# A decoder trunk on eight cores: one more chunk ahead of the lead in each feed-forward step, VectorE steps alternated, and the first stage by weight column

## The diff under test

In the feed-forward step, TensorE does chunk fg of pair 2, first half, before the lead, and its second half after it; pair 10 is no longer split by halves. ScalarE issues a tiny Ln and the root of the second half before it drains fg of pair 1. VectorE alternates the gate's and the value's taps, and does the product of a pair within the next one. ScalarE's write into F now waits for the GELU of two pairs before. In the first pass, the first two weight blocks are laid out by column and loaded in four pieces each, at fixed arrivals of x; x is issued from two queues, ahead of the constants; the projection goes through (column, half) in FIRST_ORDER, without a lead.

```diff
@@ -63,6 +63,9 @@
     K, n = Wc.shape
     return np.ascontiguousarray(Wc.reshape(K // 128, 128, n).transpose(1, 0, 2).reshape(128, (K // 128) * n))
 
+def by_columns(blk):
+    return blk.reshape(128, 8, 4, 128).transpose(0, 2, 1, 3).reshape(128, 4096)
+
 def prep_layer_stream(inp, l):
     out = np.empty((128, FL), np.float32)
 
...
@@ -76,8 +79,8 @@
     wx = np.concatenate([kblock(inp["w_conv_out"][l], r(1024)),
                          inp["w_pool_grp"][l].transpose(1, 0, 2).reshape(128, 1024)], axis=1)
     put("wx", wx)
-    put("agl0", kblock(w_in, r(0, 512)))
-    put("agl1", kblock(w_in, r(512, 1024)))
+    put("agl0", by_columns(kblock(w_in, r(0, 512))))
+    put("agl1", by_columns(kblock(w_in, r(512, 1024))))
     put("upb", kblock(w_in, r(1024, 1536)))
     for j in range(4):
         cols = np.concatenate([r(1536 + 256 * j, 1536 + 256 * (j + 1)), r(2560 + 256 * j, 2560 + 256 * (j + 1))])
...
@@ -221,9 +224,11 @@
         "p_set", "p_halo"]
 DMA_SEMS = ["vec", "mask", "tap", "wx", "mem0", "mem1"]
 DMA_SEMS += ["ring%d" % k for k in range(NSLOT)]
+DMA_SEMS += ["agl%d_%d" % (k, c) for k in range(2) for c in range(4)]
 DMA_SEMS += ["cv%d" % g for g in range(NG)] + ["ac%d" % g for g in range(NG)]
 DMA_SEMS += ["%s%d_%d" % (n, c, s) for n in ("xt", "xld", "out") for c in range(8) for s in range(2)]
 
+FIRST_ORDER = ((0, 0), (1, 0), (0, 1), (1, 1), (2, 0), (2, 1), (3, 0), (3, 1))
 GROUPS = ((0, 4), (4, 4), (8, 3))
 
 
...
@@ -274,6 +279,7 @@
         MASKt = sb("MASK", 256, BF16)
         INVC = sb("INVC", 16, F32)
         EPSB = sb("EPS", 1, F32)
+        LNB = sb("LNB", 1, F32)
         F = [sb("F%d" % k, 1040, F32) for k in range(4)]
         GBt = sb("GB", 8 * T, BF16)
         SQ = [sb("SQ%d" % k, ST, BF16) for k in range(4)]
...
@@ -408,7 +414,8 @@
 
             def landed(i, name):
                 m = blk_no[i, name]
-                w.wait_ge("ring%d" % (m % NSLOT), 16 * (m // NSLOT + 1))
+                if m >= 2:
+                    w.wait_ge("ring%d" % (m % NSLOT), 16 * (m // NSLOT + (m % NSLOT >= 2)))
                 return RING(m)
 
             def used_up(i, name, *event):
...
@@ -451,8 +458,10 @@
                 def item(k, s):
                     kind, c = items[k]
                     blk = landed(i, "agl0" if kind == "a" else "agl1")
+                    if i == 0:
+                        w.wait_ge("agl%d_%d" % (kind == "gl", c), 16)
                     ps = claim((kind, i, c, s), ("glu" if kind == "a" else "sig", i, c, s))
-                    from_h(n, ps, blk, 512, c * 128, s).then_inc(sems[done("g_mix", kind, i, c, s)], 1)
+                    from_h(n, ps, blk, 128, c * 1024, s).then_inc(sems[done("g_mix", kind, i, c, s)], 1)
 
                 def lead(s):
                     blks = [landed(i, "agl0"), landed(i, "agl1")]
...
@@ -460,24 +469,28 @@
                     for kc in range(8):
                         w.wait_ge(*at("H", n, s, kc))
                         for ps, (kind, c) in zip(pss, items[:4]):
-                            ins = mm(ps[:], blks[kind == "gl"][:, kc * 512 + c * 128:kc * 512 + (c + 1) * 128], H(kc, s), kc == 0, kc == 7)
+                            ins = mm(ps[:], blks[kind == "gl"][:, c * 1024 + kc * 128:c * 1024 + (kc + 1) * 128], H(kc, s), kc == 0, kc == 7)
                             if kc == 7:
                                 ins.then_inc(sems[done("g_mix", kind, i, c, s)], 1)
 
                 if i == 0:
                     w.wait_ge(*at("set"))
                     unit_sums(0, 0, range(8))
-                    lead(0)
-                    unit_sums(0, 1, range(8))
-                for k in range(4 if i == 0 else 0, 8):
-                    item(k, 0)
-                    if k == 0 and l == 0:
-                        unit_sums(u, 1, (6, 7))
-                    if k == 1:
-                        norm_sum(n, 1)
-                lead(1)
-                for k in range(4, 8):
-                    item(k, 1)
+                    for c, s in FIRST_ORDER:
+                        item(2 * c, s)
+                        item(2 * c + 1, s)
+                        if (c, s) == (0, 0):
+                            unit_sums(0, 1, range(8))
+                else:
+                    for k in range(8):
+                        item(k, 0)
+                        if k == 0 and l == 0:
+                            unit_sums(u, 1, (6, 7))
+                        if k == 1:
+                            norm_sum(n, 1)
+                    lead(1)
+                    for k in range(4, 8):
+                        item(k, 1)
                 used_up(i, "agl0", "a", i, 3, 1)
                 used_up(i, "agl1", "gl", i, 3, 1)
 
...
@@ -700,7 +713,7 @@
                                 ins.then_inc(sems[done("g_ffn", kind, i, p, s)], 1)
 
                 def pair(p):
-                    if p in (10, 21):
+                    if p == 21:
                         for s in range(2):
                             chunk("fg", p, s)
                             chunk("fv", p, s)
...
@@ -717,6 +730,7 @@
                 chunk("fg", 1, 0)
                 norm_sum(n, 1)
                 chunk("fv", 1, 0)
+                chunk("fg", 2, 0)
                 heads = (("fg", 0), ("fv", 0), ("fg", 1), ("fv", 1))
                 blks = {"fg": landed(i, "g0_0"), "fv": landed(i, "v0_0")}
                 pss = [claim((kind, i, p, 1), ("fc", kind, i, p, 1)) for kind, p in heads]
...
@@ -726,14 +740,16 @@
                         ins = mm(ps[:], blks[kind][:, kc * 512 + p * 128:kc * 512 + (p + 1) * 128], H(kc, 1), kc == 0, kc == 7)
                         if kc == 7:
                             ins.then_inc(sems[done("g_ffn", kind, i, p, 1)], 1)
-                for p in range(2, 15):
+                chunk("fg", 2, 1)
+                both("fv", 2)
+                for p in range(3, 15):
                     pair(p)
                 for oc in range(8):
                     blk = landed(i, "d0_%d" % (oc // 2))
                     pss = [claim(("d0", i, oc, s), ("xadd", "d0", i, oc, s)) for s in range(2)]
                     for kc in range(11):
                         for s in range(2):
-                            w.wait_ge(*at("act", i, kc, s if kc == 10 else 1))
+                            w.wait_ge(*at("act", i, kc, 1))
                             col = kc * 256 + oc % 2 * 128
                             ins = mm(pss[s][:], blk[:, col:col + 128], half(ACTV[pair_slot(kc)], s), kc == 0, kc == 10)
                             if kc == 10:
...
@@ -795,6 +811,10 @@
                 w.wait_ge(*at(*ln_event))
                 act(out, out, AF.Exp, scale=-0.5).then_inc(sems[done("a_norm", *event)], 1)
 
+            def ready_ln():
+                w.wait_ge(*at("set"))
+                act(LNB[:], EPSB[:], AF.Ln, bias=EPSB[:], scale=1.0)
+
             def norm_rstd(n, s):
                 w.wait_ge(*at("nsum", n, s))
                 rstd(RS(s), psum("nsum", n, s)[:], ("nln", n, s), ("rs", n, s))
...
@@ -827,24 +847,23 @@
                     act(half(GB(c), s), psum("gl", i, c, s)[:], AF.Sigmoid, scale=1.0).then_inc(sems[done("a_mix", "sig", i, c, s)], 1)
 
                 if i == 0:
+                    for c in range(1, 8, 2):
+                        h.dma_start(out=XT[0][c], in_=xT[0, c * 128:(c + 1) * 128, 0:ST]).then_inc(sems["xt%d_0" % c], 16)
                     unit_squares(0, 0, range(8))
                     unit_rstd(0, 0)
-                    unit_squares(0, 1, (0, 1))
                     sig(0, 0)
-                    unit_squares(0, 1, (2, 3, 4, 5))
-                    sig(1, 0)
-                    unit_squares(0, 1, (6, 7))
+                    unit_squares(0, 1, range(8))
                     unit_rstd(0, 1)
-                    sig(2, 0)
-                    sig(3, 0)
+                    for c, s in FIRST_ORDER[1:]:
+                        sig(c, s)
                 else:
                     if l == 0:
                         unit_rstd(u, 1)
                     norm_rstd(n, 1)
                     for c in range(4):
                         sig(c, 0)
-                for c in range(4):
-                    sig(c, 1)
+                    for c in range(4):
+                        sig(c, 1)
 
                 def up(g):
                     for s in range(2):
...
@@ -1012,6 +1031,8 @@
                     ps = psum("fg", i, p, s)
                     w.wait_ge(*at("fg", i, p, s))
                     act(UB[2 * (p % 2)][:, 2 + s * ST:2 + (s + 1) * ST], ps[:], AF.Copy, scale=1.0).then_inc(sems[done("a_ffn", "fgc", i, p, s)], 1)
+                    if p >= 2:
+                        w.wait_ge(*at("gelu", i, p - 2, 1))
                     act(fb, ps[:], AF.Identity, scale=vcol(lb + 80 + p * 3 + 2)).then_inc(sems[done("a_ffn", "fc", "fg", i, p, s)], 1)
 
                 def val(p, s):
...
@@ -1052,8 +1073,9 @@
                 halo(1)
                 gate(0, 0)
                 val(0, 0)
+                ready_ln()
```

(65 more changed lines are left out.)

## What the kernel has to compute

```python
for l in range(2):                                   # x: (16, 2048, 1024)
    h = rms_norm(x, mix_norm_g[l])
    a, gl, u_pool, g_conv, g_pool = split(h @ w_in[l])      # 512, 512, 512, 1024, 1024
    yc = causal_dwconv(a * sigmoid(gl), conv_dw_w[l]) + conv_dw_b[l]    # 31 taps
    yc = silu(layer_norm(yc)) @ w_conv_out[l]
    yp = grouped(multiscale_pool(u_pool), w_pool_grp[l]) * pool_scale[l]
    x = x + (sigmoid(g_conv) * yc + sigmoid(g_pool) * yp) @ w_out[l]
    x = x + cross_attention(rms_norm(x, xattn_norm_g[l]), mem_n)        # 4 heads
    up = causal_dwconv(rms_norm(x, ffn_norm_g[l]) @ w_up[l], ffn_dw_w[l])   # 2 x 2816, 3 taps
    gate, val = split(up)
    x = x + (gelu(gate) * val) @ w_down[l]
return rms_norm(x, final_norm_g)
```

## Baseline

| | before |
|---|---|
| time, median of the runs | 3918.44 us |
| profiled execution, its own time | 3918.11 us |
| its span, slowest core | 3916.6 us |
| spans of the eight cores | 3910.3 to 3916.6 us |
| TensorE (PE) busy | 3785.9 us, 97% |
| VectorE (DVE) busy | 2579.8 us, 66% |
| ScalarE (ACT) busy | 1919.6 us, 49% |
| mean granted TensorE clock | 0.995 |
| PE's waits for ACT H / ACT F / DVE H / DMA RING | 27.3 / 20.4 / 19.7 / 16.1 us |

### Its profile

The page is one execution under the profiler, slowest core; times in us unless marked ns, Lnnn a source line. Parts: engine busy times, 40 slices in busy tenths (PEclk is TensorE's granted clock), DMA queues, the critical chain, the costliest instruction groups (busy, mean ns, idle before and its releaser), DMA issues.

```text
span 3916.6 us, 55372 instructions; the slowest of 8 cores (3910.3 to 3916.6 us)
## 1 busy us (share of the span) xinstructions
PE 3785.9 (97%) x17818; PEld 1776.3 (45%) x18176; DVE 2579.8 (66%) x3384; ACT 1919.6 (49%) x3811; POOL 186.4 (5%) x379
## 2 busy tenths in 40 slices
PE   6999999999999999999999999999999999999998
PEld 2444444444444445444454444544445444454443
DVE  3648766487665876659666497564966658656677
ACT  3545445454455544455454464445645445453544
POOL 1000010000000000000010000100000000000000
PEclk9999999999999999999999999999999999999999
DMA  7553353533853246323475434544347523363242
GB/s 138 129 87 70 69 97 76 88 70 68 168 134 61 54 75 120 67 52 71 98 156 118 85 62 76 100 78 81 71 100 154 119 47 76 67 112 61 52 79 73
DMA packets 108807, 348.14 MB, mean 89 GB/s; under 512 B 11888, under 2 KB 46960, under 8 KB 83952
## 3 DMA queue, kind: packets, MB, share of 16 engines
q0 software_dynamic: 41760, 275.11, 39.5%
q1 hardware_dynamic: 66768, 69.46, 5.8%
HBM read 586.05 MB, written 16.78 MB: 154 GB/s over the span
## 4 chain that ended last, share of the span: by engine, by line
PE 78%; DVE 10%; issue 5%; ACT 4%; DMA 2%; SPq 1%; DVEq 0%; ACTq 0%; POOLq 0%; POOL 0%
PE ps L418 78%; DVE F L1095 4%; ACT AR L787 1%; DVE X L1092 1%; DVE GB L1095 1%; DVE H L1095 1%; DMA AR<-xT 1%; DMA AR<-AR 1%; ACT F L787 1%; DVE F L1311 1%; ACT RS L787 1%; DVE SQ L1092 1%; DVE AR L1092 0%; ACT L787 0%; SPq L1486 0%
## 5 line engine op out<-in xcount | busy, mean ns | idle before, releaser
L418 PE MATMUL ps<-H,RING 128*128 128x512 bf16 x10036 | 2255.3, 381 | 68.8 <-ACT F L787 20.4
L418 PEld LDWEIGHTS ps<-H,RING 128*128 128x128 bf16 x10240 | 1002.1, 98 | 1276.4 <-issue 106.6
L418 PE MATMUL ps<-AR,RING 128*128 128x512 bf16 x4766 | 1059.3, 379 | 5.2
L787 ACT ACTIVATE AR<-ps 128x512 bf16<-128x512 f32 (+1 forms) x1040 | 586.4, 598 | 615.7 <-PE ps L418 596.3
L1095 DVE SCALAR_TENSOR_TENSOR F<-AR,VEC,F 128x1024 f32<-128x1024 bf16 (+1 forms) x576 | 688.0, 1194 | 114.3 <-ACT F L787 72.6
L418 PEld LDWEIGHTS ps<-AR,RING 128*128 128x128 bf16 x4864 | 475.1, 98 | 574.5 <-issue 3.9
L1092 DVE TENSOR_TENSOR X<-ps,X 128x512 f32<-128x512 f32 x512 | 342.5, 686 | 260.8 <-PE ps L418 252.7
L787 ACT ACTIVATE SQ<-X 128x512 bf16<-128x512 f32 x384 | 240.6, 629 | 495.5 <-DVE X L1092 488.6
L787 ACT ACTIVATE GB<-F 128x1024 bf16<-128x1024 f32 (+1 forms) x224 | 206.9, 937 | 353.3 <-DVE F L1095 353.1
L1362 POOL DMA_DIRECT2D RING<-wst x280 | 149.7, 535 | 3435.4 <-PE ps L418 3398.9
L787 ACT ACTIVATE GB<-ps 128x512 bf16<-128x512 f32 x240 | 138.4, 601 | 344.4 <-PE ps L418 251.1
(11 more groups left out here) (79 smaller groups left out, 1911.0 us busy)
## 6 DMA issues: line engine op xcount, KB each, us to landing
RING<-wst POOLq DMA_DIRECT2D x184, 1024.0 KB, 9.3
RING<-wst POOLq DMA_DIRECT2D x64, 704.0 KB, 7.4
RING<-wst POOLq DMA_DIRECT2D x32, 768.0 KB, 6.4
AR<-AR SPq DMA_DIRECT2D x256, 64.0 KB, 4.7
X<-xT SPq DMA_DIRECT2D x64, 256.0 KB, 10.8
yT<-X SPq DMA_DIRECT2D x64, 256.0 KB, 7.8
AR<-xT SPq DMA_DIRECT2D x40, 256.0 KB, 7.6
WX<-wst POOLq DMA_DIRECT2D x8, 1280.0 KB, 17.6
```

Source lines behind the costliest of these rows:

```text
L418: return h.matmul(ps, lhsT=lhsT, rhs=rhs, start=start, stop=stop)
L787: return h.activation(out=out, in_=in_, func=func, **kw)
```

## Measured

The kernel needs nearly the same time, 0.19% more.

| | before | after |
|---|---|---|
| ratio of times, after to before | | 1.0019, 95% interval 1.001 to 1.0027 |
| executions that were not disturbed | 3915.0 to 3923.9 us | 3921.5 to 3928.8 us |
| profiled span, slowest core | 3916.6 us | 3919.9 us |
| mean granted TensorE clock, dies | 0.995 / 0.996 | 0.990 / 0.990 |

The kernel became slower by 0.19%, about 7.4 us. Many executions of both kernels were disturbed on one or both dies (the medians over all of them are 4137.6 us before and 3999.61 us after); the ratio leaves those out. The forecast was 3935 us, 17 us slower: the right side, but over twice the size.

The account below looks back on a forecast made before the run. It took TensorE, busy for 97% of the span, as the bound, so only its idle stretches could change. 3918 - 22 (first stage) + 39 (eight feed-forward passes) = 3935 us, with 3890 to 3965 us holding it 8 times in 10.

Parts of the forecast that it names:

- the right side: Whole kernel: slower, 3935 us against 3918; chance 0.89 of staying within 2%, 0.07 of slower by over 2%.
- The wait for the bank: Feed-forward, pair 3: TensorE stalls about 7.5 us a pass for the PSUM bank that the extra chunk took.
- The two waits that go: Feed-forward: idling of 2.10 us for H and 2.52 us at the eleventh pair vanishes, 4.6 us a pass.
- The clock behind the wait: Feed-forward, after the new idling: TensorE's matmuls run slow, adding 2 us a pass.
- The sum of a pass: Feed-forward, each of eight passes: 7.5 + 2 - 4.6 = 4.9 us longer, 39 us in all.
- The first stage: First pass: first matmul on weights starts near 18 us instead of 40.62, and the stage ends 22 us earlier.
- a hold of about 5 us: First pass: x's second half and the later weight columns hold TensorE back once, for about 5 us.

## Review

### Why the prediction was right in kind and wrong in size

The main cause of the outcome: the extra chunk (fg of pair 2, first half), which TensorE now does ahead of the four-chunk lead, keeps a PSUM bank that pair 3 is next to claim, and ScalarE empties that bank only after the first two GELUs. TensorE idles 6.9 to 7.2 us for it in each of eight passes, 55.4 us in all, and then runs for some microseconds at 1.2 GHz. With the chunk alone taken out of the changed kernel the time is 3860.17 us, 1.5% under the kernel before; with the chunk alone put into the kernel before it is 3948.04 us, 0.8% over. So the rest of the change, taken together, gains about 58 us, and this one chunk takes back 65.

The Trainium skill, page "PSUM — Partial Sum Buffer", section "Specifications (TRN2)", gives eight banks of 2 KiB, or 512 FP32 values, a partition. The kernel declares eight tiles of 512 f32, one bank each, and the trace agrees with the count: TensorE stops at the chunk that, counted from the extra one, would need a ninth.

**The wait for the bank.** The forecast counted banks: the lead's end to the freeing Identity, about 12.7 us, less 24 matmuls of work, gives 7.5 us. Measured: ScalarE starts on the lead at 299.06 us and the Identity ends at 311.52, 12.5 us; the wait is 6.88 us. Place and mechanism were right, the size 0.6 us too large, mostly as TensorE's work behind the lead reached to 304.79 us, 5.7 us and not 5.2.

**The two waits that go.** The forecast took away 4.6 us a pass, for a wait for H ahead of the lead and one that it placed at the eleventh pair, the split one. Both are gone: on the profiled core the eight waits for H summed to 17.5 us and the eight others to 20.0 us, 4.7 us a pass, and in the kernel after no wait for VectorE's H is longer than 0.3 us on its slowest core, and none for a bank is left but the new one. The place was read wrongly: the second wait stood ahead of pair 13 (counting from 0), where TensorE claims the banks that ScalarE empties behind the split pair 10. In the kernel without the chunk, where pair 10 is whole, it is gone as well, but VectorE's new order is in that kernel too, so which of the two removes it stays open.

**The clock behind the wait: the term that failed.** The forecast added 2 us a pass for slow matmuls after the new idling. As a price that was about right: with 32 redundant matmuls in place of the wait, a step was 2.0 us shorter and the granted clock stayed at 1.00. But the sum needs the difference to before, and the kernel before paid as well; the forecast put that at nothing, without a reason. On its profiled core, six of the eight steps ran slowly after one of their two short waits:

```profile
797.00:801.00 4.00, 4.00 (x12) 1.51 (x11) 4.00 (x7) 0.00 (x0) 0.00 (x0) 0.57 0.00 0
801.00:805.00 4.00, 4.00 (x21) 1.78 (x19) 0.31 (x1) 0.00 (x0) 0.00 (x0) 1.00 0.02 4
1834.80:1838.80 4.00, 4.00 (x12) 1.43 (x11) 3.69 (x5) 2.18 (x5) 0.00 (x0) 0.57 0.00 0
2244.50:2248.50 4.00, 4.00 (x12) 1.47 (x11) 3.42 (x6) 0.00 (x0) 0.00 (x0) 0.57 0.00 0
2814.50:2818.50 4.00, 4.00 (x13) 1.45 (x12) 3.74 (x4) 2.40 (x8) 0.00 (x0) 0.57 0.00 0
3207.00:3211.00 4.00, 4.00 (x12) 1.46 (x11) 3.40 (x6) 0.00 (x0) 0.00 (x0) 0.57 0.00 0
3678.00:3682.00 4.00, 4.00 (x12) 1.50 (x11) 3.89 (x6) 0.00 (x0) 0.00 (x0) 0.57 0.00 0
```

These are stretches of 4 us of the kernel before, behind its waits of 2.1 to 2.5 us, with 12 or 13 matmuls each at a mean clock of 0.57; the second row is the stretch that follows the first, with 21 at 1.00. One less the clock, times 4 us, is 1.7 us in each of the six, 10.3 us in all, or 1.3 us a pass. The kernel after, in the 8 us from TensorE's restart behind the long wait, three of the eight passes:

```profile
311.67:319.67 8.00, 8.00 (x26) 3.14 (x27) 6.58 (x7) 5.49 (x13) 0.53 (x1) 0.69 0.03 3
...
1757.03:1765.03 8.00, 8.00 (x30) 3.28 (x31) 6.85 (x8) 5.27 (x11) 0.53 (x1) 0.78 0.10 12
...
3697.49:3705.49 8.00, 8.00 (x26) 3.09 (x27) 6.58 (x7) 5.09 (x11) 0.53 (x1) 0.67 0.05 6
```

Over the eight, the same product sums to about 17 us, 2.2 us a pass. With the records of the six complete cores, the time at the lower clock while TensorE was busy cost 1.3 us a step before and 2.3 us after. So the change adds 1.0 us a pass by the clock and not 2. The table of before gave a mean clock of 0.995, which should have raised the question: half a per cent of its span is 18 us. The Trainium skill, page "TensorE: Matmul & The Clock Gate", section "HAM oscillation — how this bites in real kernels", tells of the same fall to the lower level when TensorE waits between bursts; for the wait of 6.9 us this case agrees with it: with the wait filled by redundant matmuls the mean granted clock was 0.998, against 0.990.

**The sum of a pass.** The forecast had 7.5 + 2 - 4.6 = 4.9 us. On the mean of the six complete cores the new wait is 6.9 us, 4.9 us of waiting is gone (other short waits for H with it), and the clock adds 1.0: 3.0 us. From the norm sum inside the feed-forward step to the one in its down projection, a step grew by 2.6 us. The last 0.4 us isn't attributed. It isn't the chunk's: without the chunk a step is 5.5 us shorter than before, of which the waits explain 3.8 and the clock 1.3, and 0.4 us is left there too.

**The first stage.** The forecast was a first weight matmul near 18 us, and the stage 22 us earlier. In the mean of the eight cores the first weight matmul moved from 40.0 to 16.3 us, 23.8 us earlier, and the convolution behind it from 80.5 to 63.1, only 17.4. The forecast's 22 is nearly all of the 22.6 us from 40.62 to 18, although it named a hold of about 5 us in between. From the first weight matmul to the convolution, TensorE's waits grew from 3.0 to 4.7 us, and the time lost to matmuls further apart than 0.22 us, about half of it in the first 7 us, from 3.7 to 7.8 us. On the slowest core of after, 1.23 us then go to a wait for the convolution's copies, which stood in the chain of work. At the first norm sum 16.3 us are left. With this stage alone the kernel took 3904.54 us, 13.4 us less than before (the interval allows 7 to 18).

**Together.** 8 times 2.6 less 16.3 is 4.5 us by the trace, 7.4 us by the timed ratio; the forecast had 39 less 22. A net of 17 us between two terms of opposite sign left no room for an error of 18 us in the one and 6 us in the other, and the larger error was the eightfold one. The two errors pulled opposite ways: that the forecast missed by only 10 us is in part luck.

### What to carry to other kernels

When a chunk of work is pulled forward into a wait, count the PSUM banks from it to the chunk that will claim the same bank, and find where in the reader's program order that bank is emptied: here filling 1.2 us of idling cost 6.9 us of it 24 matmuls behind the lead. A chunk that is issued earlier also needs its reader to come earlier (this was not tried here); otherwise it is better left where it was. A price for a slow clock belongs in a sum only as the difference to what the kernel before already pays, and a stage of an eight-core kernel is better read as the mean over cores than on the slowest.

### What the runs showed of the hardware that was not expected

Redundant work made the kernel faster: 32 matmuls whose results are overwritten, in each of eight passes, shortened each feed-forward step by 2.0 us and raised the mean granted clock from 0.990 to 0.998; the ratio to before went from 1.0019 (1.001 to 1.0027) to 0.9985 (0.9957 to 1.0012). And short waits are not safe either: of sixteen waits of 2.1 to 2.8 us in a kernel that is busy for 97% of its span, six were followed by a stretch at the lower clock level and ten were not, with the same work around them. On all eight cores it was 48 of 128, while each of the 64 waits of about 7 us in the kernel after had such a stretch at its end.
